# A decoder layer in one kernel: the next attention unit's scores, maxima and exponentials are issued ahead of this unit's projection tile, turns and transposes

## The chip, the core and the metric

The kernel runs on one core of a Trainium2 chip. The metric is the device time of one execution in microseconds (us); less is better. The engines are TensorE (PE; its weight loads are PEld), VectorE (DVE), ScalarE (ACT), GpSimd (POOL) and SyncE (SP, which issues most transfers). Each engine takes its instructions strictly in the order in which the program lists them and meets the others through semaphores.

## What is computed

One layer, 512 tokens of width 1024. Three groups of heads read the same normalised input; their outputs go through one output projection, and a two-level mixture of experts follows. Cut to what matters:

```
xn = rms_norm(x);  u = xn @ w_in                       # lru x, lru gate, q, k, v, memory q
y_lru  = rg_lru(u[lru x], u[lru gate])
s      = q[block, head, c] @ k[head, c].T / 8          # 4 heads, two halves c, causal
p      = softmax(s)[c=0] - lam * softmax(s)[c=1]
y_diff = rms_norm(p @ v)
y_mem  = softmax(mq @ mk.T / sqrt(128)) @ mv           # 4 heads, 256 memory rows
x      = x + concat(y_lru, y_diff, y_mem) @ w_out
x      = x + hier_moe(rms_norm(x))                     # top-1 group of 4, top-2 of its 8 experts
```

## The kernel before

Every engine walks through one list, `plan`, that `order_of_work` writes out; each takes from every entry what falls to it, so the list sets the order on all five. Nothing is scheduled by a tool. The stages are the input norm and its transposes, the LRU, the projections, the attention, and the experts, whose 32 weight sets (3 MB each) stream through six slots.

The attention is cut in 24 units, here numbered 0 to 23. Units 0 to 7 are the memory units m0 to m7 (a block of 128 queries, two heads, 256 keys). Units 8 to 23 are the causal units d0 to d15: block b = 0 to 3, in each four heads, with 128, 256, 384 and 512 keys. A unit has these entries (`m` or `d` ahead of the letter):

- `s`: TensorE makes the scores into a bank of `ps` (L1061 for m; L1086 for d, one bank for each of two halves), VectorE their maxima (L1438, L1439; for d L1448 to L1450 for each half).
- `e`: ScalarE's exponentials with their sums, out of `ps` into `e_sb` (tile `upper`; L834, L846).
- `dc` (d only): VectorE joins the two halves (L1456 to L1459).
- `t`: TensorE transposes the probabilities into a bank of `pt` (L991), and ScalarE copies them to `p_t` (tile `work`, L789).
- `v`: TensorE multiplies them with the values (L1075, L1097) into `po`. After the last head of a d block ScalarE squares the result (L768) and VectorE adds up (L1411).

Between these lie other pieces of work, one list for each unit (`fill`): units 0 to 3 have a k tile, 4 to 6 a q tile (each 24 matmuls at L1041), unit 7 none (the last q tile comes behind its values), 8 to 11 a v tile. From unit 12 the pieces are halves of the output projection, `wo` (8 matmuls at L1041), one ahead of the unit's transposes and, in most units, a second behind them. Units 15, 19 and 23 end with `xs` (squares of a finished row block, L855), 16 and 20 have as second piece only `x2` (8 transposes of `x_sb`, L991), and 17 and 21 have `lo` and `route` (router logits at L1111 into a bank of `ps`, then some 20 small VectorE instructions from L1485 on), 18 and 22 `weigh` (L1523 to L1533).

A `turn` transposes a scaled tile (L991 from `work`) into a bank of `pt`; ScalarE takes it out (`features`, L781). So `ps` and `pt` have two banks each. A use waits until the one two before it has been read:

```
n = uses[k]
if n >= 2:
    pe.wait_ge(*freed(n - 2))
```

For `ps` that is the exponential (or the logits' read), for `pt` ScalarE's copy or VectorE's read of `x2`. SyncE waits for the values of the last unit before it loads the first expert: `sync.wait_ge(pv_done, nm + len(diff_units))`, in `first_weights`.

Of the kernel before, what the change touches and what calls it, by code (L numbers as in the profile page):

```python
# [55 lines left out]
def build(nc, a, out):  # L56
# [8 lines left out]
    def order_of_work():  # L65

        plan = [('rs', 0), ('rs', 1), ('rt', 0), ('rs', 2), ('rt', 1), ('rs', 3), ('split_x', 0), ('rt', 2), ('split_x', 1),
                ('rt', 3), ('split_x', 2), ('split_w', 0), ('split_x', 3), ('split_w', 1),
                ('tile', 'lx', 0), ('split_w', 2), ('par', 0), ('rs', TB), ('tile', 'lx', 1), ('split_w', 3), ('conv', 0),
                ('rs', TB + 1), ('rt', TB), ('tile', 'lx', 2), ('split_w', 4), ('conv', 1), ('split_x', TB),
                ('rt', TB + 1), ('tile', 'lx', 3), ('split_w', 5), ('conv', 2), ('split_x', TB + 1),
                ('tile', 'lg', 0), ('split_w', 6), ('conv', 3), ('tile', 'lg', 1), ('split_w', 7), ('tile', 'lg', 2)]
        plan += [('split_c', 'mk', q) for q in range(QUARTERS)]
        plan.append(('tile', 'lg', 3))  # L80
        pending = []
        dense = ('mk', 'mq', 'mv', 'k', 'q', 'v')

        def last_tile(name, i):

            if name in dense[:-2] and i == (MB if name in ('mk', 'mv') else TB) - 1:
                plan.extend(('split_c', dense[dense.index(name) + 1], q) for q in range(QUARTERS))

        def tile(name, i):
            last_tile(name, i)  # L90
            plan.append(('tile', name, i))
            while pending:
                plan.append(('turn', *pending.pop()))
            if name in per_head:
                plan.append(('scale', name, i))
                pending.append((name, i))

        early = [('mk', 0), ('mk', 1), ('mq', 0), ('mq', 1), ('mq', 2), ('mq', 3), ('mv', 0), ('mv', 1)]
        for n, k in enumerate(early):
            if n < NF:  # L100
                plan += [('gate', 'ga', n), ('gate', 'gx', n)]
            if n == NF:
                plan.append(('lru_a',))
            if n == NF + 2:
                plan.append(('lru_b',))
            tile(*k)

        two = lambda c, b: [('tile', f'wo{c}', (b, h)) for h in range(2)]
        fill = [[('tile', name, b)] for name in ('k', 'q', 'v') for b in tb]
        q_last = fill.pop(2 * TB - 1)[0]  # L110
        fill.insert(7, [])
        wo = lambda c, b, h: ('tile', f'wo{c}', (b, h))
        fill += [two(0, 0), two(0, 1), two(2, 0), two(1, 0) + [('xs', 0)],
                 [wo(0, 2, 0), ('x2', 0)], [wo(0, 2, 1), wo(2, 1, 0), ('lo', 0), ('route', 0)],
                 [wo(2, 1, 1), wo(1, 1, 0), ('weigh', 0)], [wo(1, 1, 1), wo(0, 3, 0), ('xs', 1)],
                 [wo(0, 3, 1), ('x2', 1)], [wo(2, 2, 0), ('lo', 1), ('route', 1)],
                 [wo(2, 2, 1), wo(1, 2, 0), ('weigh', 1)], [wo(1, 2, 1), ('xs', 2)]]
        units = [('m', u) for u in range(len(mem_units))] + [('d', u) for u in range(len(diff_units))]
        plan += [('ms', 0), ('me', 0)]
        for n, (kind, u) in enumerate(units):  # L120
            f = fill[n]
            if kind == 'd':
                plan.append(('dc', u))
            if f:
                last_tile(*f[0][1:])
            plan += f[0:1]
            plan.extend(('turn', *k) for k in pending)
            pending.clear()
            if kind == 'd' and u % NF == 0 and u > 0:
                plan.append(('scale', 'yd', u // NF - 1))  # L130
                pending.append(('yd', u // NF - 1))
            plan.append((kind + 't', u))
            if n + 1 < len(units):
                k, v = units[n + 1]
                plan += [(k + 's', v), (k + 'e', v)]
            plan += f[1:]
            plan.append((kind + 'v', u))
            if f and f[0][1] in per_head:
                plan.append(('scale', *f[0][1:]))
                pending.append(f[0][1:])  # L140
            if kind == 'm' and u % 2 == 1:
                plan.append(('scale', 'ym', u // 2))
                pending.append(('ym', u // 2))
            if (kind, u) == ('m', len(mem_units) - 1):
                plan += [('split_c', 'v', q) for q in range(QUARTERS)]
                tile(*q_last[1:])
        plan += [wo(2, 3, 0), ('x2', 2), ('scale', 'yd', TB - 1), ('turn', 'yd', TB - 1), wo(2, 3, 1), ('lo', 2)]
        plan += [('route', 2), ('weigh', 2)] + two(1, 3) + [('xs', 3), ('x2', 3), ('lo', 3), ('route', 3), ('weigh', 3)]
        return plan

    plan = order_of_work()
    lru_tiles = [('lx', f) for f in range(NF)] + [('lg', f) for f in range(NF)]
    dense = ('mk', 'mq', 'mv', 'k', 'q', 'v')
# [1624 lines left out]
```

## Time and profile before

| | |
|---|---|
| median of 3 runs | 650.32 us (649.11 to 651.48) |
| the profiled execution | 649.27 us, span 647.5 us |
| mean granted TensorE clock | 0.966 of full speed |
| busy: PE, PEld, DVE, ACT, POOL | 559.0, 333.4, 284.2, 167.7, 111.4 us |
| units 0 to 23 (first transposes to last values) | 145.3 to 348.9 us |
| expert stream | from 348.9 us; 412 GB/s from 430 to 600 us |

The profile comes from one execution; its times are us from the start of the span. A gap behind an instruction in square brackets is idle time of its engine just before it, with what ended it. Ends of matmuls are modelled and lap over the next start by 0.07 to 0.25 us, so that spacings are read from start to start.

### The profile page before, as it was taken

To read this page: it belongs to the slowest core of one execution; us is meant where nothing else is said; L and a number is where in the kernel's file an instruction comes from. 1 tells how busy PE (TensorE), PEld (TensorE's weight loads), DVE (VectorE), ACT (ScalarE), POOL (GpSimd) and SP (SyncE) were. 2 spreads that over 40 slices of the span, in tenths; PEclk is the share of its full clock that TensorE was granted. 3 is DMA by queue.
4 is the path that set the end of the run, shared out by engine and by line. 5 is a ranking of instruction groups with operands and counts; after the bars stand their busy time and mean duration, and the time that the engine had idled before them with its cause. 6 is when DMAs were issued, how large, how long until landed. Compare 5 with 4: busy or idle time off the path is not lost.

```text
span 647.5 us, 7082 instructions
## 1 busy us (share of the span) xinstructions
PE 559.0 (86%) x2527; PEld 333.4 (51%) x2527; DVE 284.2 (44%) x666; ACT 167.7 (26%) x329; POOL 111.4 (17%) x155
## 2 busy tenths in 40 slices
PE   3499999879999999999988958999999788887773
PEld 2378777658777764445554654444443333333321
DVE  4668643873624435467765643222222222211233
ACT  5243556632635232231322200101010000000010
POOL 2710032232221100010101010231122111110005
PEclk9999999979999999999989958999999998999987
DMA  8863240330300616000003997999999999999974
GB/s 307 298 275 131 99 161 0 131 130 1 127 4 2 259 53 272 1 1 32 1 34 127 398 399 272 389 413 413 412 412 414 413 410 414 409 414 413 402 306 165
DMA packets 44007, 150.77 MB, mean 233 GB/s; under 512 B 7205, under 2 KB 7368, under 8 KB 39870
## 3 DMA queue, kind: packets, MB, share of 16 engines
q1 hardware_dynamic: 38222, 137.70, 54.5%
q0 software_dynamic: 4592, 8.36, 3.4%
q10 hardware_dynamic: 1152, 4.19, 1.6%
q8 instruction: 22, 0.36, 0.2%
q14 instruction: 19, 0.16, 0.1%
HBM read 142.15 MB, written 16.25 MB: 245 GB/s over the span
## 4 chain that ended last, share of the span: by engine, by line
SPq 23%; PE 13%; DMA 6%; issue 4%; DVE 2%; POOL 1%; ACT 1%; POOLq 0%; ACTq 0%; DVEq 0%
SPq L528 18%; SPq L532 5%; PE pa L1229 4%; PE pa L1041 4%; PE po L1256 2%; DMA act_t<-in_w_expert_down 1%; DMA y_scratch<-gates_w,idx 1%; DMA xn_scratch<-act_t 1%; DMA work<-xn_scratch,idx 1%; DMA ring<-y_scratch 1%; POOL x_sb L729 1%; PE pt L1215 1%; PE pt L991 1%; PE ps L1111 1%; PE po L1097 1%
## 5 line engine op out<-in xcount | busy, mean ns | idle before, releaser
L1229 PE MATMUL pa<-upper,work 128*64 128x512 f32 x176 | 80.1, 603 | 15.9 <-DMA ring<-in_w_expert_up 9.4
L1041 PE MATMUL pa<-ring,upper 128*128 128x512 f32 x192 | 87.5, 599 | 0.0
L1229 PE MATMUL pa<-ring,work 128*64 128x512 f32 x256 | 80.1, 601 | 6.0 <-DMA ring<-in_w_expert_up 6.0
L1041 PE MATMUL pa<-ring_r 128*128 128x512 f32 x160 | 63.3, 396 | 0.0
L1675 DVE SCALAR_TENSOR_TENSOR memq<-memq,gw,pa 128x256 f32<-128x256 f32 x16 | 7.7, 480 | 121.6 <-ACT memq L939 121.6
L1229 PEld LDWEIGHTS pa<-upper,work 128*64 128x64 f32 x176 | 23.5, 139 | 69.3 <-issue 54.0
L1041 PE MATMUL pa<-x_sb_r,ring_r 128*128 128x512 f32 x128 | 53.6, 419 | 5.1 <-DVE ring_r L1579 5.1
L1041 PEld LDWEIGHTS pa<-ring,upper 128*128 128x128 f32 x192 | 34.9, 192 | 39.3 <-issue 39.3
L1041 PE MATMUL pa<-x_sb_r,act_t_r 128*128 128x512 f32 x128 | 50.8, 397 | 0.0
L1041 PE MATMUL pa<-ring_r,memq_r 128*128 128x512 f32 x128 | 41.7, 402 | 7.7 <-DVE act_t_r L1573 7.7
L1256 PE MATMUL po<-ring,memq 128*64 128x512 f32 x128 | 43.5, 642 | 2.6 <-DMA ring<-in_w_expert_down 2.6
L1256 PE MATMUL po<-upper,memq 128*64 128x512 f32 x88 | 41.7, 618 | 3.2 <-DMA ring<-in_w_expert_down 1.9
L685 POOL TENSOR_TENSOR carrier<-half_neg 1x1 f32<-1x1 f32 x31 | 9.6, 309 | 193.0 <-ACT gates_w L955 176.4
L939 ACT ACTIVATE memq<-pa 128x256 f32<-128x256 f32 x16 | 6.1, 383 | 141.3 <-PE pa L1229 141.3
L1229 PEld LDWEIGHTS pa<-ring,work 128*64 128x64 f32 x256 | 24.5, 138 | 29.7 <-issue 24.8
L991 PE MATMUL pt<-ident,upper 128*128 128x128 f32 x120 | 22.3, 318 | 16.9 <-DVE upper L1313 8.8
L1229 PE MATMUL pa<-act_t,work 128*64 128x512 f32 x80 | 35.8, 595 | 0.0
L1041 PEld LDWEIGHTS pa<-ring_r 128*128 128x128 f32 x160 | 30.7, 192 | 6.8 <-issue 1.0
L1685 DVE COPY gates_w<-po 128x512 f32<-128x512 f32 x15 | 10.4, 691 | 52.6 <-PE po L1256 52.6
L1041 PEld LDWEIGHTS pa<-ring_r,memq_r 128*128 128x128 f32 x128 | 24.8, 194 | 13.3 <-issue 8.0
L1411 DVE TENSOR_REDUCE st<-work 128x4 f32<-128x512 f32 (+1 forms) x18 | 12.3, 684 | 43.2 <-ACT work L768 43.2
L1041 PEld LDWEIGHTS pa<-x_sb_r,ring_r 128*128 128x128 f32 x128 | 24.7, 193 | 11.3 <-issue 6.6
(233 smaller groups left out, 958.6 us busy)
## 6 DMA issues: line engine op xcount, KB each, us to landing
ring<-in_w_expert_down SPq DMA_DIRECT2D x16, 1024.0 KB, 18.4
ring<-in_w_expert_gate SPq DMA_DIRECT2D x32, 512.0 KB, 16.4
ring<-in_w_expert_up SPq DMA_DIRECT2D x32, 512.0 KB, 18.0
ring<-in_w_in SPq DMA_DIRECT2D x6, 2048.0 KB, 8.3
upper<-in_w_expert_gate SPq DMA_DIRECT2D x22, 512.0 KB, 14.4
upper<-in_w_expert_up SPq DMA_DIRECT2D x22, 512.0 KB, 16.6
upper<-in_w_expert_down SPq DMA_DIRECT2D x11, 1024.0 KB, 16.4
ring<-in_w_out SPq DMA_DIRECT2D x3, 2048.0 KB, 8.8
```

The source lines that it names most:

```text
L528: sync.dma_start(slots[e % SLOTS][:, m * w + o:m * w + o + w // 2], v[e][:, o:o + w // 2]).then_inc(gate_up_in[e // 2 % RING][h], 16)
L532: sync.dma_start(slots[e % SLOTS][:, 2 * w:3 * w], wd_v[e]).then_inc(down_in[e // 2 % RING], 16)
L685: pool.tensor_tensor(carrier[0:1, i:i + 1], half_neg[0:1, 0:1], half_neg[0:1, 0:1], ALU.mult).then_inc(carried[i], 1)
L729: ins = pool.tensor_tensor(x_sb[:, b, :], x_sb[:, b, :], res[:, b, c, :], ALU.add)
L991: last = pe.transpose(dst[0:src.shape[1], o:o + src.shape[0]], src, ident[0:src.shape[0], 0:src.shape[0]])
L1041: last = pe.matmul(dst[:, :], x, y, start=(i == 0), stop=(i == len(pairs) - 1))
L1097: last = pe.matmul(po[(TB + b) % 2][:, h * HD:(h + 1) * HD], p_t[:, (nm + u) % 2, t * P:(t + 1) * P], v_sb[:, t, h * HD:(h + 1) * HD], sta ...
L1229: last = pe.matmul(pa[u][half, :].rearrange("p (w f) -> p w f", w=2), x_t[:, u, k, half], expert_gu(2 * p + s)[:, :, k, :], start=(k == 0) ...
L1256: last = pe.matmul(po[h][half, :], h_t[:, u, i, half], expert_d(2 * p + s)[:, i, h * 512:(h + 1) * 512], start=(i == 0), stop=(i == 1))
L1411: dve.tensor_reduce(st[:, 0, n, 0:g], sq[:, n % 2, :].rearrange("p (g d) -> p g d", g=g), AX, ALU.add).then_inc(ss_ready, 1)
L1675: dve.scalar_tensor_tensor(h_sb, silu, gw[:, p % LISTS, :], pa[p % 2][:, FE:2 * FE], ALU.mult, ALU.mult).then_inc(h_ready, 1)
L1685: dve.tensor_copy(y_sb[:, 512:1024], po[1][:, :]).then_inc(y_copied1, 1)
```

## The change

For each unit the next unit's `s` and `e` move up: from behind this unit's transposes `t` to ahead of its first piece of work (only `dc` of this unit stays ahead of them). All five engines follow, as they read the same list.

```diff
@@ order_of_work, the loop over units @@
             f = fill[n]
             if kind == 'd':
                 plan.append(('dc', u))
+            if n + 1 < len(units):
+                k, v = units[n + 1]
+                plan += [(k + 's', v), (k + 'e', v)]
             if f:
                 last_tile(*f[0][1:])
             plan += f[0:1]
...
                 plan.append(('scale', 'yd', u // NF - 1))
                 pending.append(('yd', u // NF - 1))
             plan.append((kind + 't', u))
-            if n + 1 < len(units):
-                k, v = units[n + 1]
-                plan += [(k + 's', v), (k + 'e', v)]
             plan += f[1:]
             plan.append((kind + 'v', u))
```

The number and kind of instructions stay; no transfer is added or taken away, and no semaphore's condition is changed.

On TensorE, at the end of a memory unit (here unit 4; L991 from `work` are turns, from `upper` the unit's transposes, L1075 its values, L1061 scores, L1041 the next projection tile):

```order
 L991 MATMUL pt<-ident,work 128x128 x8
 L991 MATMUL pt<-ident,upper 128x128 x4
+L1075 MATMUL po<-memq,work 128x128 x4
 L1061 MATMUL ps<-memq 128x256 x2
-L1075 MATMUL po<-memq,work 128x128 x4
 L1041 MATMUL pa<-x_sb_r,ring_r 128x512
```

The scores stood between the transposes and the values that need the transposes; now the values follow the transposes at once, and the scores behind them belong to one unit further on.

On ScalarE, at units 7 and 8 (L834 exponentials of m, L846 of d, L781 a turn's features, L789 the copy of transposed probabilities, L882 the splitting of the v weights, L805 the copy of a v tile):

```order
 L789 ACTIVATE work<-pt 128x512
-L834 ACTIVATE upper,rs<-ps,nb 128x256 x2
-L781 ACTIVATE upper<-pt,cols 128x4x128
-L789 ACTIVATE work<-pt 128x512
 L846 ACTIVATE upper,rs<-ps,nb 128x128 x2
+L781 ACTIVATE upper<-pt,cols 128x4x128
+L789 ACTIVATE work<-pt 128x512
 L882 ACTIVATE memq_r<-ring 128x1024 x4
```

The exponentials of unit 8 stood behind the features and the copy of unit 7; now they stand ahead of both.

On ScalarE, at units 15 to 17 (L856 ends the row squares, L768 squares a finished block):

```order
 L856 ACTIVATE cnt<-st_in 128x1
 L768 ACTIVATE work<-po 128x512
+L846 ACTIVATE upper,rs<-ps,nb 128x384 x2
 L789 ACTIVATE work<-pt 128x384
 L846 ACTIVATE upper,rs<-ps,nb 128x384 x2
 L781 ACTIVATE upper<-pt,cols 128x4x128
 L789 ACTIVATE work<-pt 128x384
-L846 ACTIVATE upper,rs<-ps,nb 128x384 x2
```

The copy of unit 16's probabilities (the first L789) stood right behind L768; now the two exponentials of unit 17 lie between.

## Rows read from the trace of the kernel before

**Rows 1.** Page, 40 slices of 16.2 us: busy tenths, clock, DMA share.
```profile
PE   3499999879999999999988958999999788887773
PEclk9999999979999999999989958999999998999987
DMA  8863240330300616000003997999999999999974
```
**Rows 2.** Waits of SyncE's queue: total us, times, longest.
```profile
SPq L528 <- PE po L1097: 108.1, 1, 108.1
```
**Rows 3.** Timeline, TensorE ahead of the units and in unit 0: start, us.
```profile
118.68 0.66 PE L991 MATMUL pt<-ident,work 128*128 128x128 f32 x4 [2.15 <-DVE work L1405]
137.39 0.77 PE L1041 MATMUL pa<-x_sb_r,ring_r 128*128 128x512 f32 x1 [4.49 <-DVE ring_r L1579]
```
**Rows 4.** Timeline, unit 4: transposes, scores, copy, values.
```profile
182.23 0.63 PE L991 MATMUL pt<-ident,upper 128*128 128x128 f32 x4 [0.81 <-ACT upper L781]
182.70 1.03 PE L1061 MATMUL ps<-memq 128*128 128x256 f32 x4
182.90 0.60 ACT L789 ACTIVATE work<-pt 128x512 f32<-128x512 f32 x1 [0.33 <-PE pt L991]
183.64 1.13 PE L1075 MATMUL po<-memq,work 128*128 128x128 f32 x8
```
**Rows 5.** Timeline, unit 7, PE, ACT and DVE.
```profile
203.19 0.66 PE L991 MATMUL pt<-ident,work 128*128 128x128 f32 x4 [0.55 <-DVE work L1405]
203.88 0.69 ACT L781 ACTIVATE upper<-pt,cols 128x512 f32<-128x512 f32 x1 [0.30 <-PE pt L991]
204.22 0.49 PE L1086 MATMUL ps<-upper 64*128 64x128 f32 x4
205.10 1.16 PE L1075 MATMUL po<-memq,work 128*128 128x128 f32 x8 [0.39 <-ACT work L789]
206.31 0.37 ACT L846 ACTIVATE upper<-ps,nb 128x128 f32<-128x128 f32 x1 [0.26 <-DVE nb L1450]
```
**Rows 6.** Timeline, unit 8.
```profile
216.53 0.35 DVE L1459 SCALAR_TENSOR_TENSOR upper<-upper,rr 128x128 f32<-128x128 f32 x1
218.16 0.68 ACT L781 ACTIVATE upper<-pt,cols 128x512 f32<-128x512 f32 x1
219.15 0.46 PE L1097 MATMUL po<-upper,work 128*128 128x128 f32 x2 [0.56 <-ACT work L789]
```
**Rows 7.** Timeline, unit 12, its transposes.
```profile
244.46 0.44 PE L991 MATMUL pt<-ident,upper 128*128 128x128 f32 x2 [0.88 <-DVE upper L1459]
```
**Rows 8.** Timeline, units 15 and 16: maxima, joining, transposes, copy.
```profile
271.30 0.30 DVE L1448 TENSOR_TENSOR ps<-ps,cmask 128x128 f32<-128x128 f32 x1 [0.30 <-PE ps L1086]
273.40 0.58 ACT L846 ACTIVATE upper<-ps,nb 128x384 f32<-128x384 f32 x1 [0.32 <-DVE nb L1450]
279.44 0.62 DVE L1459 SCALAR_TENSOR_TENSOR upper<-upper,rr 128x384 f32<-128x384 f32 x1
280.12 0.55 PE L991 MATMUL pt<-ident,upper 128*128 128x128 f32 x3 [1.34 <-DVE upper L1459]
280.75 0.49 ACT L789 ACTIVATE work<-pt 128x384 f32<-128x384 f32 x1 [2.84 <-PE pt L991]
281.44 1.16 PE L991 MATMUL pt<-ident,x_sb 128*128 128x128 f32 x8
```
**Rows 9.** Timeline, units 20 and 21.
```profile
317.46 0.65 PE L991 MATMUL pt<-ident,upper 128*128 128x128 f32 x4 [0.21 <-DVE upper L1459]
328.73 2.39 PE L1111 MATMUL ps<-wr,act_t 128*128 128x40 f32 x16 [2.20 <-ACT upper L846]
```
**Rows 10.** Windows: length, busy PE, PEld, DVE, ACT, POOL, clock, DMA share, GB/s.
```profile
146.00:206.00 60.00, 56.04 (x308) 46.00 (x307) 23.53 (x43) 25.21 (x59) 12.84 (x14) 1.00 0.10 36
330.00:332.00 2.00, 2.00 (x12) 2.00 (x11) 0.74 (x5) 0.00 (x0) 0.00 (x0) 0.52 0.65 262
332.00:334.00 2.00, 2.00 (x8) 1.30 (x8) 1.75 (x12) 0.21 (x1) 0.00 (x0) 0.63 0.00 0
```

## The prediction

> **What bounds the kernel now.** First the page's slices [rows 1]: TensorE is at nine tenths or more almost throughout slices 9 to 21 (146 to 356 us), which hold the attention, with the DMA engines mostly idle; from slice 22 on they are near full and stay so to the end. So there are two regimes, and the question is what ties them. The waits of SyncE's queue tell it [rows 2]: it stands still for 108.1 us until the last attention unit's values are done, and only then loads the first expert. The stream has no slack behind that point, so what the attention gains or loses before its last values comes out at the end one for one. Units 0 to 23 run from 145.3 to 348.9 us and TensorE's order is fixed, so I read its timeline for every place where it stood still. Over the 24 units it waits some 11.6 us in all, in pieces of 0.3 to 2.2 us; that is the most that a better order could give, apart from what the clock does.
>
> **What is removed, added, moved.** No instruction and no transfer is added or dropped, and SyncE's own list does not change. Two things change. The scores leave their place between a unit's transposes and its values. And on ScalarE and VectorE the next unit's exponentials and maxima now stand ahead of this unit's copy of transposed probabilities.
>
> *Cover lost, units 0 to 6.* In unit 4 the transposes end near 182.86, ScalarE's copy (0.60) at 183.50, the values start at 183.64 [rows 4]. Between them TensorE made the scores, 1.03 long of which 0.16 lies under the next start: 0.87 of useful work exactly where the values had to wait anyway. Moved away, the wait of 0.8 to 0.9 is bare while the 0.87 is paid elsewhere, where a tile of 5.7 follows and nothing was waited for. Seven units are alike (one row stands for them): 7 x 0.87 = **+6.1**. If the copy came sooner without the scores beside it, it would be less; but its start is set by the end of the transposes, not by the scores, so I take the whole.
>
> *The same, units 9 to 11.* There the scores are short: two units lose 0.42 and unit 11, with 256 keys, 0.63: **+1.5**.
>
> *Unit 7* has no tile of its own. Its scores now start at about 202.5, right behind unit 6's values. VectorE's second maximum and ScalarE's second exponential follow 2.1 behind a score's start as now (204.22 to 206.31 [rows 5]), but VectorE is first held by the scaling of the q tile, so the exponential ends near 205.05. Only then come the turn's features and the copy; from the features' start to the values it takes 1.22 (203.88 to 205.10). So the values start at 206.3 and not 205.1: **+1.2**, although the 0.55 wait ahead of the turn goes.
>
> *Unit 8.* VectorE ends the joining at 216.88 [rows 6] and now goes on with unit 9's maxima, 1.6 for two halves of 128 keys (of the 2.1 in rows 5, 0.5 is the scores'); ScalarE's exponentials end at 219.05. Behind them queue the copy of the v tile (0.6), the features (0.68) and the probabilities (0.3). Values at 220.65 instead of 219.15: **+1.5**.
>
> *Units 16 and 20.* Their only work between transposes and values is `x2`, and it needs both banks of `pt`; the second is the one that this unit's copy must empty. Joining in unit 16 ends at 280.06 and cannot come sooner, as it waits for the square of the block before [rows 8]. From the first maximum to the second exponential's start it takes 2.10 (271.30 to 273.40), the exponential 0.67, the copy 0.5: the bank is free at about 283.4, where the copy now ends near 281.24. The second half of `x2` starts at 283.45. Now it starts half a microsecond behind 281.44, at 281.95, with the same scores done ahead of it in either order: **+1.5**. The gain of unit 16's own 1.34 wait, of which the moved scores cover 0.85, is in this. Unit 20 has 512 keys (2.3 for the maxima, 0.8, 0.6): the same working gives **+1.6**, its 0.21 wait [rows 9] included. Units 12 to 15, 17 to 19 and 21 to 22 have a tile of 3.4 or the logits of 1.9 as cover for the late copy; I put nothing there.
>
> *Gained.* In unit 0 TensorE waits 4.49 for the k weights [rows 3], a wait set by VectorE's scans ahead of the splitting; unit 1's scores fall in it: **-0.9**. Unit 12's wait of 0.88 [rows 7] goes whole, since the exponentials no longer hold up the block's square. Unit 18 has a like wait of 0.88, which ends when the routing lets VectorE join; 0.85 of scores cover it. Together **-1.75**. In unit 21 the logits wait 2.20 for the bank of `ps` that the exponential just issued must free [rows 9]; with a tile in between it is free in time: **-2.2**.
>
> Sum without the clock: 6.1 + 1.5 + 1.2 + 1.5 + 1.5 + 1.6 - 0.9 - 1.75 - 2.2 = **+8.55**.
>
> *The clock.* After the 2.20 wait the granted clock falls to the lower level, 1.2 instead of 2.4 GHz, and stands at 0.52 and 0.63 over the next 4 us [rows 10]: 2 x 0.48 + 2 x 0.37 = 1.7 of full-speed work lost, which goes with the wait. But the change makes four waits of about its length, in units 7 (2.3), 8 (2.0), 16 (2.3) and 20 (1.9), each at 1.7 if the clock falls. From none to four: 0 to +6.8. I take one: of the two waits of such a length in this trace the 2.20 was followed by a fall, and the 2.15 ahead of the units [rows 3] was not (the clock's digit for 113 to 130 us is nine [rows 1]), and only two of the four are longer. The two cancel.
>
> TensorE: Matmul & The Clock Gate, section "A second HAM failure mode: psum-queue depth-cycling", of the Trainium skill says that frequent short pauses between groups of matmuls can make the clock swing between its levels. The trace speaks against it at this spacing: from 146 to 206 us TensorE has pauses of up to 1.0 every unit and the clock is granted at 1.00 [rows 10]. By the row the bare waits of 0.8 cost no clock; by the rule they would, which is the third rival below.
>
> So 649.27 + 8.55 = 657.8 for an execution like the profiled one, which lies 1.05 below the median of 650.32; forecast **658.5 us**.
>
> **The rivals.**
> - *Only cover is lost.* If the exponentials are always through before the copy is due, units 7, 8, 16 and 20 cost about -0.1, 0.4, -0.55 and 0.1, not 5.8 in all, and no new long wait fells the clock (-1.7): 8.55 - 5.95 - 1.7 = +0.9, about 651. For it: TensorE's tiles are long. Against it: rows 8 show no slack on VectorE at the joining, and nothing starts it sooner.
> - *Faster.* The deeper lookahead would decide if ScalarE's copy did not set the start of the values: then the 6.1 and 1.5 are nil, and of 11.6 of waits the gains of 4.85 and the clock's 1.7 stay, less something in units 16 and 20: about 642 to 646. It decides from the point where the copy lands less than 0.2 behind the transposes; rows 4 show 0.64.
> - *The clock falls at most new waits.* Three or four times 1.7, or a swing through the memory units: 658.5 + 4, about 662 to 664.
> - *Nothing is seen at the end*, since the stream hides it: the whole change would be eaten after 348.9. Rows 2 speak against it: the first load itself waits. 650.
>
> **How the numbers follow.** Forecast as worked out 0.64, only cover 0.13, clock 0.10, faster 0.07, nothing 0.06. The forecast's own range is 655 to 662 (one clock fall fewer or more, and half of the lost cover of one kind). The range for 8 in 10 takes in most of the clock's case and part of the second: **652.5 to 663**. Within 0.3% is 1.95 us, about what a measurement of this kernel can tell; "only cover" lies near that border and is split between same and slower. Faster 0.08, same 0.10, slower 0.82.
>
> **What the profile after would show.** Right: TensorE waits of 0.7 to 0.9 "by ACT L789" ahead of L1075 in each memory unit; one of about 2 ahead of the values in units 7 and 8; a wait on ScalarE's L789 in the middle of `x2` in units 16 and 20; no wait at unit 21's logits and none at unit 12's transposes; last values near 357, and a stretch from there to the end as long as now (298.6). Wrong: if the values start less than 0.5 behind the transposes, if ScalarE's copies in units 16 and 20 come ahead of the exponentials' end, or if the clock falls in the memory units. A wait that I have overlooked would most likely stand on VectorE in units 17 to 22, whose list is now joined more tightly to ScalarE's.

## The result, and the profile after

| | before | after |
|---|---|---|
| median | 650.57 us (649.11 to 651.48, 4 runs) | 657.13 us (656.39 to 658.43, 4 runs) |
| profiled execution, span | 649.27, 647.5 us | 656.39, 654.6 us |
| mean granted clock | 0.966 | 0.956 |
| last attention unit's values start | 347.70 us | 353.43 us |

The changed kernel is slower: ratio 1.0112, 95% interval 1.0090 to 1.0134, so +6.6 us by the medians. Forecast were 658.5 us, a cost of 8.2 over the median then shown (650.32).

The page after, slices against [rows 1]:

```profile
PE   3599999879887999989998968999999878877773
PEclk9599999899999999999999957999999899999988
DMA  8863330330300607000002997999999999999973
```

The regimes are the same: TensorE through the attention, the DMA engines from slice 22 on (counted from 0). The clock's 5 in slice 2 (16 to 33 us) changes nothing that follows: unit 0's k tile starts at 137.32, before at 137.39. What differs lies mostly in the attention. The wait of SyncE's queue that ties the two is still there, against [rows 2] (columns: total us, times, longest):

```profile
SPq L528 <- PE po L1097: 104.3, 1, 104.3
```

From the start of the last values to the end of the span it is 299.8 us before and 301.1 after. So 5.7 of the span's 7.0 us (647.52 to 654.56) come ahead of that point, and 1.3 behind it.

The waits of TensorE after, from 143 to 355 us (columns as above):

```profile
PE po L1075 <- ACT work L789: 9.4, 8, 2.2
PE po L1097 <- ACT work L789: 4.5, 5, 1.4
PE pt L991 <- ACT work L789: 3.7, 2, 2.1
```

The values of all eight memory units (L1075) and of five causal ones (L1097), and both `x2` (L991 waiting for `work`), now wait for ScalarE's copy of the probabilities: 17.6 us in 15 waits. The same view of before, over the same units, has 3.4 us in six waits on that copy (four, 2.0 in all, in the causal units, and two, 1.4 in all, in the memory units). It also has 5.5 on VectorE's joining (3.3) and on the exponential at the logits (2.2), which are no longer there after. From the view of before:

```profile
PE pt L991 <- DVE upper L1459: 3.3, 4, 1.3
PE ps L1111 <- ACT upper L846: 2.2, 1, 2.2
PE po L1097 <- ACT work L789: 2.0, 4, 0.8
```

The timeline after, at the places of [rows 3] to [rows 9] (start, length, engine, instruction, in brackets the idle time just before and its releaser):

```profile
137.32 0.47 PE L1041 MATMUL pa<-x_sb_r,ring_r 128*128 128x512 f32 x1 [2.95 <-DVE ring_r L1579]
139.45 0.50 PE L1041 MATMUL pa<-x_sb_r,ring_r 128*128 128x512 f32 x1 [0.50 <-DVE ring_r L1579]
...
175.35 1.16 PE L1075 MATMUL po<-memq,work 128*128 128x128 f32 x8 [1.88 <-ACT work L789]
...
184.93 0.60 ACT L789 ACTIVATE work<-pt 128x512 f32<-128x512 f32 x1 [0.32 <-PE pt L991]
185.67 1.13 PE L1075 MATMUL po<-memq,work 128*128 128x128 f32 x8 [0.78 <-ACT work L789]
...
208.42 0.37 ACT L846 ACTIVATE upper<-ps,nb 128x128 f32<-128x128 f32 x1 [0.26 <-DVE nb L1450]
208.78 0.68 ACT L781 ACTIVATE upper<-pt,cols 128x512 f32<-128x512 f32 x1
209.35 0.60 ACT L789 ACTIVATE work<-pt 128x512 f32<-128x512 f32 x1
210.00 1.16 PE L1075 MATMUL po<-memq,work 128*128 128x128 f32 x8 [2.15 <-ACT work L789]
...
226.71 0.46 PE L1097 MATMUL po<-upper,work 128*128 128x128 f32 x2 [1.40 <-ACT work L789]
...
253.79 0.38 PE L991 MATMUL pt<-ident,upper 128*128 128x128 f32 x2
...
290.84 0.48 ACT L789 ACTIVATE work<-pt 128x384 f32<-128x384 f32 x1
291.37 0.71 PE L991 MATMUL pt<-ident,x_sb 128*128 128x128 f32 x4 [2.08 <-ACT work L789]
...
329.17 0.72 PE L991 MATMUL pt<-ident,x_sb 128*128 128x128 f32 x4 [1.63 <-ACT work L789]
...
336.18 1.88 PE L1111 MATMUL ps<-wr,act_t 128*128 128x40 f32 x16
```

The row at 185.67 is the bare wait of unit 4, forecast between 0.7 and 0.9. The row at 175.35 is that of unit 3, and it is more than twice as long: before, it waited 1.02 already, because ScalarE still splits weights (L882) and squares (L768) ahead of its copy, and the 0.87 of lost cover came on top. Around 209 ScalarE is busy without a pause: the exponential of unit 8 ends, then come the features and the copy, and TensorE's values of unit 7 start as the copy ends. 253.79 (unit 12's transposes) and 336.18 (the logits) have no bracket any more.

The clock, in windows of the profile after (length, busy PE, PEld, DVE, ACT, POOL, granted clock, DMA share, GB/s):

```profile
138.00:144.00 6.00, 5.50 (x26) 4.15 (x25) 5.20 (x7) 2.78 (x8) 0.31 (x1) 1.00 0.32 125
210.00:212.00 2.00, 2.00 (x11) 1.82 (x12) 0.69 (x1) 0.75 (x1) 0.00 (x0) 0.79 0.04 8
212.00:214.00 2.00, 2.00 (x6) 1.54 (x6) 1.66 (x2) 2.00 (x3) 0.00 (x0) 0.50 0.00 0
214.00:216.00 2.00, 2.00 (x9) 1.63 (x8) 2.00 (x3) 1.15 (x2) 0.00 (x0) 0.86 0.00 0
290.00:294.00 4.00, 2.63 (x15) 1.79 (x16) 3.79 (x10) 1.05 (x3) 0.00 (x0) 1.00 0.00 0
```

Between 138 and 360 us it fell once: behind unit 7's wait of 2.15, and not behind unit 16's of 2.08 or unit 3's of 1.88. The fall made the q tile behind it (210.91 to 218.23) 7.32 long where before it took 5.70 (206.02 to 211.72).

Piece by piece: each measured figure is by how much the spacing between two starts grew from before to after. Where a scores block lies between the two starts in one order only, its length is taken off. With the rest named below they add up to 5.7.

| place | forecast | measured |
|---|---|---|
| unit 0's k tile and before | -0.9 | -2.3 |
| covers of units 0 to 5 | +5.2 | +5.25 |
| units 6 and 7 | +2.1 | +1.9 |
| clock behind unit 7 | (one fall) +1.7 | +1.6 |
| unit 8 | +1.5 | +1.0 |
| units 9 to 11 | +1.5 | +2.0 |
| unit 12 | -0.9 | -1.1 |
| unit 16 | +1.5 | +1.0 |
| unit 18 | -0.85 | -1.0 |
| unit 20 | +1.6 | +1.5 |
| logits' wait and the clock behind it | -3.9 | -4.0 |

The rest, some -0.1, is spread over the units between.

### The profile page after: what moved, and what is told of

The parts are those of the page before. It is cut to its first block, busy times and chain, and to the rows that moved or that the text cites. A ratio compares the mean times of both kernels' runs of the same rounds, so it can differ in the third digit from the quotient of the medians.

```text
span 654.6 us, 7078 instructions
## 1 busy us (share of the span) xinstructions
PE 559.9 (86%) x2527; PEld 334.2 (51%) x2527; DVE 283.3 (43%) x666; ACT 166.5 (25%) x329; POOL 111.5 (17%) x155
## 4 chain that ended last, share of the span: by engine, by line
PE 48%; SPq 23%; DVE 8%; issue 7%; DMA 7%; ACT 5%; POOL 2%; POOLq 0%; ACTq 0%; DVEq 0%
PE pa L1041 32%; SPq L528 18%; SPq L532 5%; PE pa L1229 4%; PE pt L991 3%; PE po L1256 2%; PE ps L1086 2%; DMA act_t<-in_w_expert_down 1%; PE po L1097 1%; PE po L1075 1%; DVE act_t_r L1573 1%; DMA y_scratch<-gates_w,idx 1%; DVE ring_r L1579 1%; DMA ring<-y_scratch 1%; DMA work<-xn_scratch,idx 1%
## 5 line engine op out<-in xcount | busy, mean ns | idle before, releaser
L1229 PE MATMUL pa<-upper,work 128*64 128x512 f32 x176 | 83.1, 622 | 15.8 <-DMA ring<-in_w_expert_up 7.9
L1229 PE MATMUL pa<-ring,work 128*64 128x512 f32 x256 | 83.0, 613 | 7.0 <-DMA ring<-in_w_expert_up 7.0
L1041 PE MATMUL pa<-ring,upper 128*128 128x512 f32 x192 | 87.4, 599 | 0.0
L1041 PE MATMUL pa<-ring_r 128*128 128x512 f32 x160 | 63.6, 397 | 0.0
L1041 PE MATMUL pa<-x_sb_r,ring_r 128*128 128x512 f32 x128 | 54.4, 425 | 3.9 <-DVE ring_r L1579 3.9
L1041 PEld LDWEIGHTS pa<-ring,upper 128*128 128x128 f32 x192 | 34.6, 190 | 41.1 <-issue 41.1
L1041 PE MATMUL pa<-x_sb_r,act_t_r 128*128 128x512 f32 x128 | 51.1, 399 | 0.0
L1041 PE MATMUL pa<-ring_r,memq_r 128*128 128x512 f32 x128 | 42.1, 406 | 8.0 <-DVE act_t_r L1573 8.0
L1256 PE MATMUL po<-ring,memq 128*64 128x512 f32 x128 | 41.8, 613 | 1.9 <-DMA ring<-in_w_expert_down 1.9
L1041 PEld LDWEIGHTS pa<-ring_r 128*128 128x128 f32 x160 | 30.7, 192 | 7.0 <-issue 1.0
L846 ACT ACTIVATE upper<-ps,nb 128x128 f32<-128x128 f32 (+3 forms) x32 | 16.9, 528 | 66.1 <-DVE nb L1450 48.5
L991 PE MATMUL pt<-ident,upper 128*128 128x128 f32 x120 | 21.3, 305 | 13.1 <-DVE upper L1313 8.7
L1041 PEld LDWEIGHTS pa<-ring_r,memq_r 128*128 128x128 f32 x128 | 25.1, 196 | 13.7 <-issue 8.4
## 6 DMA issues: line engine op xcount, KB each, us to landing
ring<-in_w_expert_gate SPq DMA_DIRECT2D x32, 512.0 KB, 16.2
upper<-in_w_expert_up SPq DMA_DIRECT2D x22, 512.0 KB, 16.2
```

Source lines behind the costliest of these rows:

```text
L846: act_e.activation(e_sb[:, u % 2, c, 0:n], ps[PS[('sd', u, c)] % 2][:, 0:n], ACT.Exp, bias=nb[:, i:i + 1], scale=QK_DIM ** -0.5, accum_out ...
L991: last = pe.transpose(dst[0:src.shape[1], o:o + src.shape[0]], src, ident[0:src.shape[0], 0:src.shape[0]])
L1041: last = pe.matmul(dst[:, :], x, y, start=(i == 0), stop=(i == len(pairs) - 1))
L1229: last = pe.matmul(pa[u][half, :].rearrange("p (w f) -> p w f", w=2), x_t[:, u, k, half], expert_gu(2 * p + s)[:, :, k, :], start=(k == 0) ...
L1256: last = pe.matmul(po[h][half, :], h_t[:, u, i, half], expert_d(2 * p + s)[:, i, h * 512:(h + 1) * 512], start=(i == 0), stop=(i == 1))
```

## The experiments

All are timed against the kernel before, run beside them, and the ratio stands with its 95% interval. Six of the ten do nothing but set, unit by unit, where the next unit's `s` and `e` stand. The lists are written short here. A unit n in EARLY has them ahead of its first piece of work (the change), one in MID has `s` ahead of its transposes and `e` behind them, and all others have both behind the transposes (before):

```diff
+            ahead = [(k + 's', v), (k + 'e', v)]        # of units[n + 1]
+            if n in EARLY: plan += ahead
             plan += f[0:1]
...
+            if n in MID: plan += ahead[:1]
             plan.append((kind + 't', u))
+            if n in MID: plan += ahead[1:]
+            if n not in EARLY + MID: plan += ahead
             plan += f[1:]
```

**The causal units alone.**

```diff
-EARLY = 0 to 22                      # after
+EARLY = 7 to 22; MID = none
```

> The changed kernel, but in units 0 to 6 the next unit's scores, maxima and exponentials go back behind the transposes; from unit 7 on they stay ahead. Theory (two costs: scores no longer cover the copy, 0.87 in each of seven memory units, less the 0.9 that unit 1's scores save in unit 0's wait for weights; and exponentials ahead of the copy in units 7, 8, 16, 20): 5.2 us come back, less about 1 where the order changes over, as unit 8's scores then follow unit 7's at once and wait for their bank: about 653. The bare waits of 0.7 to 1.9 ahead of L1075 are gone in units 0 to 6. Rival (only the exponentials ahead of the copy cost): about 657, no change. Rival (the clock alone): no move beyond 1.7 either way, by the granted clock.

Measured 651.29 us against 650.64, ratio 1.0016 (0.9997 to 1.0035), about 1.0 us slower by the ratio and not clear of zero; 653 was expected. The waits of units 8, 16 and 20 are where they were (1.40, 2.08, 1.62). Unit 7's is shorter, its scores wait 0.58 for a bank instead, and the clock stays up behind it:

```profile
204.04 0.49 PE L1086 MATMUL ps<-upper 64*128 64x128 f32 x2 [0.58 <-ACT upper L834]
206.98 1.16 PE L1075 MATMUL po<-memq,work 128*128 128x128 f32 x8 [1.44 <-ACT work L789]
```

**The memory units alone.**

```diff
-EARLY = 0 to 22
+EARLY = 0 to 6; MID = none
```

> The other half alone: ahead in units 0 to 6, behind the transposes, as in the kernel before, from unit 7 on. Theory: the kernel before plus 5.2: about 655.8. With it the two halves give the whole: the second half (units 7 to 22) is worth +1.5 or so in sum, as its costs (1.2 + 1.5 + 1.5 + 1.5 + 1.6) and its gains (0.9 + 0.9 + 2.2 and a clock fall) nearly cancel. Rival (exponentials ahead of the copy are the whole cost): about 650.6, as before.

Measured 654.61 us, ratio 1.0059 (1.0041 to 1.0078), 3.8 us slower; 655.8 was expected. TensorE's waits on the copy in units 0 to 6 are those of the changed kernel (0.69 to 0.93, in unit 0 1.25, and in unit 3 1.88, where before had 1.0 already), and the logits wait 2.20 as before. The halves together make 4.9 us and the whole 7.3 by its ratio. In the profiles, from the start of unit 0's k tile to unit 7's values, they add up: the stretch grew by 3.4 here, by 1.5 with the causal units alone, and by 5.0 in the whole. Behind unit 7 the whole has the clock's fall, 1.6, and neither half has one there. The other 0.8 is within the intervals. So most of the cost lies in the memory units.

**The copy ahead of the exponentials on ScalarE.** This is the changed kernel on TensorE and VectorE. On ScalarE alone, in units 7, 8, 16 and 20, the next unit's exponentials go behind this unit's copy. What they find there is the same.

```diff
+act_plan = list(plan)                                  # ScalarE walks this one
+for n in (7, 8, 16, 20):
+    act_plan.remove(('de', n - 7))
+    act_plan.insert(act_plan.index(('mt', n) if n < 8 else ('dt', n - 8)) + 1, ('de', n - 7))
```

> The changed kernel, but on ScalarE alone, in units 7, 8, 16 and 20, the exponentials of the next unit stand behind this unit's copy of its probabilities instead of ahead of it; all other engines as changed. Theory: the waits of 2.15 (unit 7), 1.40 (8), 2.08 (16) and 1.63 (20) fall to 0.8, 1.0, 0.3 and 0.3, in all 4.5 less some 0.3 where the scores then wait for a later exponential: about 652.8, and a clock fall less in executions where the wait of unit 7 caused one. Rival (VectorE's maxima or the transposes' late input set these waits, not ScalarE's order): no change, 657.

Measured 650.57 us, ratio 0.9998 (0.9982 to 1.0014): the four swaps give back 6.6 us of medians, 2.2 more than expected. Unit 7 and unit 16 in its timeline:

```profile
208.49 0.59 ACT L789 ACTIVATE work<-pt 128x512 f32<-128x512 f32 x1
209.13 1.16 PE L1075 MATMUL po<-memq,work 128*128 128x128 f32 x8 [0.83 <-ACT work L789]
209.31 0.38 ACT L846 ACTIVATE upper<-ps,nb 128x128 f32<-128x128 f32 x1
...
286.28 0.49 ACT L789 ACTIVATE work<-pt 128x384 f32<-128x384 f32 x1 [2.84 <-PE pa L1041]
286.82 0.71 PE L991 MATMUL pt<-ident,x_sb 128*128 128x128 f32 x4 [0.19 <-ACT work L789]
```

The copy now runs ahead of the exponential, and the waits go from 2.15 to 0.83 (unit 7), 1.40 to 0.98 (unit 8), 2.08 to 0.19 (unit 16) and 1.63 to 0.30 (unit 20): 5.0 us. With unit 7's wait the clock's fall went as well, 1.6, which is about what the sum of 652.8 had left out. This shows the mechanism of those four terms: it is the order on ScalarE, not the work on it. What is left, the covers lost and the waits gained, comes to nothing, as in the rival "only cover is lost", which put such a kernel at 651.

**The logits' gain alone.**

```diff
-EARLY = 0 to 22
+EARLY = 21, 22; MID = none
```

> The kernel before, with the next unit's scores and exponentials ahead only in units 21 and 22. Theory: the wait of 2.20 ahead of the logits goes, and with it the clock fall behind it in those executions that have one (1.7 each); at the changeover unit 22's scores wait 1.2 for their bank: 1.0 to 2.7 less than before, about 648.8. Rival (the logits' wait only moves, into the values or the next tile): 650.6. With mixed at 645.9 this says how much of its gain is this one place.

Measured 646.84 us against 651.02, ratio 0.9927 (0.9908 to 0.9945), 3.6 to 6.0 us faster and thus more than expected. The logits (at 328.38) no longer wait, but the scores of unit 22 meet a bank that is not yet free, and take 2.25 where they take 1.13 when nothing holds them:

```profile
321.79 2.25 PE L1086 MATMUL ps<-upper 64*128 64x512 f32 x4
```

From unit 20's transposes to the last values it is 30.24 us before (317.46 to 347.70) and 27.67 here (317.97 to 345.64): 2.6 gained. That is about the 2.20 of the wait and the 1.7 of the clock less 1.1 for the bank. What the runs gain above 2.6 is not located. The profiled execution, 648.06, is the slowest of the six and the one with the lowest granted clock (0.954, the others up to 0.972), so it need not show what the others gained.

**The parts that paid, put together.** Where unit 12 and unit 18 wait for VectorE's joining, the scores ahead of the transposes cover it; with the exponentials behind the transposes the copy is not held up.

```diff
-EARLY = 0 to 22
+EARLY = 21, 22; MID = 12 to 19
```

> A version meant to take the gains without the costs. Units 0 to 11 and 20: as in the kernel before. Units 12 to 19: the next scores stand just ahead of this unit's transposes, behind its projection piece, and the exponentials behind the copy. Units 21 and 22: ahead of everything, as changed. Theory: unit 12's wait of 0.88 falls by 0.6, unit 16's 1.34 by 0.85 less 0.3 at the second half of its x2, unit 18's 0.88 by 0.85, unit 21's 2.20 goes less about 1 for a bank still held at the changeover, and with it the clock fall where there was one: 3 to 4 below the kernel before, about 647. Rival (such waits are taken up elsewhere): 650.6. Every us that the last values come earlier shows at the end, if the stream has no slack.

Measured 645.89 us, ratio 0.9915 (0.9896 to 0.9934). The logits wait no more, nor do the transposes of unit 18, and unit 12's wait of 0.88 is down to 0.25. Unit 16's of 1.34 [rows 8] is down to 0.50, and its `x2` waits no more than 0.2 for the copy:

```profile
279.24 0.55 PE L991 MATMUL pt<-ident,upper 128*128 128x128 f32 x3 [0.50 <-DVE upper L1459]
...
319.51 0.29 PEld L1086 LDWEIGHTS ps<-upper 64*128 64x128 f32 x2 [0.82 <-ACT upper L846]
```

The second row is the bank's wait inside unit 22's scores. It is the same price as in the run before, and it is left.

**With the k tile's wait filled too.** Unit 0 has a wait of 4.49 [rows 3], and the scores of unit 1 fit in it.

```diff
-EARLY = 21, 22
+EARLY = 0, 21, 22
```

> The version mixed, with unit 1's scores ahead of unit 0's k tile besides. Theory (a score block inside the wait for the k weights both fills 0.9 of it and leaves it short enough that the clock is not taken down over the tile behind it, worth 1.4 more; the values of unit 0 then wait 1.27): 1.0 less than mixed, about 644.9. Rival (the clock falls there whatever is done): 0.4 more than mixed, about 646.3; the granted clock over 137 to 143 us decides.

Measured 643.99 us, ratio 0.9888 (0.9872 to 0.9905): 7.3 us faster than before, and the lowest median of all kernels here, though its interval laps over that of mixed.

```profile
138.62 0.47 PE L1041 MATMUL pa<-x_sb_r,ring_r 128*128 128x512 f32 x1 [2.65 <-DVE ring_r L1579]
```

Set against mixed, the k tile starts 1.3 later in this profile (138.62 and 137.33), and the last values start at the same time (342.25 and 342.23). From the tile's start to the last values the stretch is 1.3 shorter. How much of the 1.9 between the medians is unit 0's is not settled by this.

**The change without its unit 0.**

```diff
-EARLY = 0 to 22
+EARLY = 1 to 22; MID = none
```

> The changed kernel with only unit 1's scores and exponentials put back behind unit 0's transposes. Theory: the wait for the k weights grows from 2.95 + 0.5 to about 4, the clock falls over the k tile, which takes 8 instead of 6.5, and unit 0's values no longer wait 1.27: 1.0 more than the changed kernel, about 658.2. Rival (no link between this block and the clock): 0.4 less, about 656.7, with the clock at 1.00 over 137 to 143 us in the profile.

Measured 657.84 us, ratio 1.0109 (1.0084 to 1.0133), the same as the changed kernel's 1.0112. So unit 0's part shows in no difference, though the 1.0 us that was expected would fit into these intervals too. The profile has a wait of 3.84 ahead of the k tile, and a granted clock of 0.56 from 138 to 144 us. It also has two falls that the profile after lacks, behind unit 3's wait of 1.88 and unit 16's of 2.08, and none behind unit 7's 2.15:

```profile
137.81 0.76 PE L1041 MATMUL pa<-x_sb_r,ring_r 128*128 128x512 f32 x1 [3.84 <-DVE ring_r L1579]
```

**Work that does nothing, in the same wait.** The kernel before, with unit 0's score matmuls issued twice into the same banks. The second pass repeats the first, so nothing that is computed changes.

```diff
@@ mem_scores @@
-for i in (0, 1):
+for i in (0, 1, 0, 1) if u == 0 else (0, 1):
```

> The kernel before in its own order, but unit 0's score matmuls are issued twice, into the same bank with the same result, so that TensorE does one useless block of 0.9 in its wait for the k weights. Theory (in the five profiles with unit 1's scores in this wait the k tile behind it took 6.5, in the five without 8.0 to 8.4 with the clock at the lower level; it is the work in the wait that keeps the clock up, not what work it is): the wait falls to about 3, the clock stays at 1.00 over 137 to 143 us, the tile takes 6.5, and the kernel is 1.5 faster than before although it does more: 649.5. Rival (the clock goes by something else that the new order changes): wait 3, tile 8.0, time as before, 651.

Measured 650.78 us against 650.84, ratio 0.9994 (0.9977 to 1.0011). The time was missed, while the clock did what was expected:

```profile
100.78 0.69 DVE L1405 TENSOR_TENSOR work<-pa,st 128x512 f32<-128x512 f32 x1 [1.41 <-POOL st L622]
...
133.76 1.89 PE L1061 MATMUL ps<-memq 128*128 128x256 f32 x8
...
138.34 0.47 PE L1041 MATMUL pa<-x_sb_r,ring_r 128*128 128x512 f32 x1 [2.69 <-DVE ring_r L1579]
```

The granted clock from 138 to 144 us is 1.00 and the k tile 6.5 long instead of 8.0, with a wait of 0.52 in mid-tile for VectorE's next splitting. The tile starts 0.95 later than in [rows 3], but the doubled scores are not why: it still waits 2.69 for VectorE, and VectorE's work was 0.92 behind long before them, at 100.78, where the profile of before has

```profile
99.86 0.69 DVE L1405 TENSOR_TENSOR work<-pa,st 128x512 f32<-128x512 f32 x1 [1.41 <-POOL st L622]
```

Over the twelve profiles this instruction starts between 99.74 and 101.06, so it is a spread between executions. From it to unit 0's transposes it is 45.4 us in before and 43.9 here: the profile does show 1.5 gained. The medians do not (the interval just reaches -1.5), and the mean granted clock is 0.959 over these twelve executions and 0.959 over the 23 of before. In this profile the fall behind the logits is longer by about as much as the k tile gained; whether that is so in most executions is open.

**One unit further ahead.** `s` and `e` of unit n + 2 stand where before has those of unit n + 1, behind the transposes (behind the values in units 17 and 21), and units 0 and 1 start ahead of the loop. The exponentials should then never be what anything waits for.

```diff
+ahead = [(k + x, v) for k, v in units[n + 2:n + 3] for x in 'se']
 plan.append((kind + 't', u))
+plan += (ahead + f[1:] + [(kind + 'v', u)]) if n not in (17, 21) else (f[1:] + [(kind + 'v', u)] + ahead)
```

> Lookahead kept, cover given back: unit 1's scores are made ahead of all units, and in every unit the scores, maxima and exponentials of the unit after the next stand right behind this unit's transposes (in units 17 and 21 behind its values), so that they lie between transposes and values as in the kernel before, and the exponentials stand behind the copy. Against the changed kernel only these places differ. Theory (not the lookahead cost time, but the lost cover and the exponentials ahead of the copy): the bare waits ahead of the values go, unit 12's and unit 18's waits and unit 21's wait for the logits' bank stay away, unit 16's 1.34 and unit 20's 0.2 are back: the kernel before less 0.9 (unit 0) less 1.4 (the clock that holds over unit 0's tile) less 0.9, 0.85, 2.2 and a clock fall in some executions: about 643.5. Rival (reading ahead itself costs, by more work between a score and its use): at or above the changed kernel, 657.

Measured 648.68 us against 651.02, ratio 0.9954 (0.9938 to 0.9970). Faster than before, but 5 us short of what was expected. Around unit 18's joining:

```profile
297.85 0.15 DVE L1450 TENSOR_SCALAR nb<-mx 128x1 f32<-128x1 f32 x1
298.82 0.62 DVE L1459 SCALAR_TENSOR_TENSOR upper<-upper,rr 128x384 f32<-128x384 f32 x1
299.49 0.55 PE L991 MATMUL pt<-ident,upper 128*128 128x128 f32 x3 [1.82 <-DVE upper L1459]
```

VectorE takes the maxima of a unit two further on and only then joins this one, for which TensorE stands still. Such waits at the transposes are 5.8 us in all (0.89, 1.08, 1.82 and 1.84 in units 12, 16, 18 and 22, and a small one), where before has 3.3. Behind the 1.82 the clock fell (length, busy PE, granted clock, DMA share, GB/s):

```profile
302.00:304.00 2.00, 2.00 (x4) 0.50 0.03 8
```

One part did what was expected. The scores lie again between transposes and values, and the waits of the values of units 0 to 6, 7.3 us after, are 1.8 (0.42, 1.02 and 0.36 in units 0, 3 and 6; before has the 1.02 alone). So those waits come from the cover that was lost, not from scoring ahead as such.

**The same, joined sooner.** For five units `s` and `e` go behind the next unit's joining, so that VectorE joins first.

```diff
-BEHIND = (17, 21)
+BEHIND = (11, 15, 17, 19, 21)        # in these, behind the next unit's dc
```

> The version two_ahead, but where VectorE has other work between, the scores, maxima and exponentials of the unit after the next do not stand ahead of the next unit's joining: those of units 13, 17, 19, 21 and 23 come behind the joining of units 12, 16, 18, 20 and 22. Theory (two_ahead missed its forecast because VectorE's maxima stood ahead of the joining, so that units 18 and 22 waited 1.82 and 1.84 and unit 12 still 0.88, and one of these waits took the clock down): unit 12's wait goes, those of 18 and 22 fall by the 2.1 and 2.3 of the maxima to nothing, no clock fall in the attention; less 0.4 of cover lost in unit 11 and perhaps 1 of waits for a bank behind units 12 and 16: about 645. Rival (the waits of 18 and 22 come from the routing alone): 648.7 as two_ahead.

Measured 648.57 us against 650.84, ratio 0.9975 (0.9962 to 0.9988): no gain over the last, and missed again. The waits at the transposes are gone but for 0.3, and the scores now wait for a bank of `ps` (0.45 to 1.24 in three units, 2.8 in all):

```profile
300.07 2.02 PE L1086 MATMUL ps<-upper 64*128 64x512 f32 x4 [1.24 <-ACT upper L846]
```

A causal unit takes both banks. Scores two units ahead can't start before the exponentials of the unit between have been made, whatever the place in the list. With two banks this depth only chooses where to wait. That more banks would free it wasn't tried.

## Why the prediction was right, and where it was not

*What bounds, and that it comes out one for one.* Right, with an uncertainty that I had not stated. Over the twelve profiled executions the stretch from the start of the last values to the end is 298.8 to 302.8 us long, and it does not follow the change (302.8 for mixed, 298.8 for two_ahead_join, 299.3 for unit0_late). What makes it vary is open. In the profile after it added 1.3 of the 7.0. I had forecast it as long as now. The last values were forecast to be done near 357, and were at about 354.6 (1.2 behind their start of 353.43).

*Cover lost in the memory units.* Right in place, and in size for the sum, +5.25 for six units; but the units are not alike, and one row could not stand for them. Unit 4, whose row I had read, grew by 0.57 only: its bare wait is 0.78, but the wait ahead of its transposes fell from 0.81 to 0.53. Unit 0 grew by 1.15 (wait 1.27), as unit 1's exponentials there stand ahead of the copy; the four others by 0.86 to 0.90. That the two misses cancel is luck. And unit 3's wait became 1.88, as long as those for which I feared for the clock, and I had not named it. The copy did not come sooner without the scores beside it, and that decides against "faster", which needed it within 0.2 of the transposes: it starts as they end, at 184.93, and ends at 185.53.

*Units 7 and 20.* Right, with waits of 2.15 and 1.63 where 2.3 and 1.9 were forecast, and ScalarE's order as the cause, which the swap of copy and exponentials shows.

*Unit 8 and unit 16*, each 1.5 forecast and 1.0 measured. The cause is right, as the swap shows, and the size failed in the chain from the joining to the copy. In unit 8 the second exponential starts 1.5 behind the end of the joining (223.39 to 224.87) where I had 1.8. ScalarE's copy of the v tile, features and probabilities, added up as 1.6, take 1.34 from the first start to the last end (225.23 to 226.57), as they lap over each other. In unit 16 two things fell short by about 0.25 each. The joining ends at 288.26 and the copy at 291.32, 3.06 later against 3.34 in my sum. And the joining, of which I said that it "cannot come sooner", ends 5.08 behind the start of unit 15's values where before it took 5.33:

```profile
223.04 0.35 DVE L1459 SCALAR_TENSOR_TENSOR upper<-upper,rr 128x128 f32<-128x128 f32 x1
225.23 0.59 ACT L805 ACTIVATE upper<-pa 128x512 f32<-128x512 f32 x1
226.28 0.29 ACT L789 ACTIVATE work<-pt 128x128 f32<-128x128 f32 x1
...
287.64 0.62 DVE L1459 SCALAR_TENSOR_TENSOR upper<-upper,rr 128x384 f32<-128x384 f32 x1
288.31 0.55 PE L991 MATMUL pt<-ident,upper 128*128 128x128 f32 x3
290.27 0.58 ACT L846 ACTIVATE upper<-ps,nb 128x384 f32<-128x384 f32 x1 [0.32 <-DVE nb L1450]
```

The transposes at 288.31 have no bracket: unit 16's wait of 1.34 is gone, as counted.

*Units 9 to 11*, 1.5 forecast, 2.0 measured. The waits on the copy are 0.74 in each, where before had 0.32, 0.32 and none: 1.6, as forecast. The other 0.4 is in the spacing of blocks that now follow each other in another order, a little over 0.1 a unit. I had counted nothing for that.

*Unit 0.* This is the step that failed most: I counted 0.9 for the scores and no clock. [Rows 3] show its wait of 4.49; the clock behind it I had not looked at. It is 1.00 in the window of after shown above, and before it was

```profile
138.00:144.00 6.00, 6.00 (x19) 4.73 (x18) 4.50 (x5) 2.30 (x5) 0.38 (x1) 0.64 0.25 97
```

so that the k tile is now 6.5 long and was 8.0. Over the twelve profiles the clock there is 1.00 in all seven with one more block of scores in the stretch ahead of the tile, and 0.56 to 0.64 in all five without. What it is worth in time is less clear than the profiles say: unit0_late against after and scores_twice against before give nothing, mixed_unit0 against mixed 1.9 us with intervals that overlap.

*Unit 12, unit 18, the logits.* Right: with the clock behind the logits -5.65 forecast, -6.1 measured.

*The clock.* One fall expected among four new long waits, and one came, behind the longest (2.15). That was partly luck. The new waits of 1.8 us or more are three and not four, and one of them is unit 3's (1.88), while units 8 and 20 stayed at 1.40 and 1.63. In all profiles together there are fourteen waits of 1.8 to 2.2 us within the units, and seven were followed by a fall. The three at the logits, all 2.20, were all followed by one. By length, 2.15 was followed by a fall once and once not, 2.08 once and twice not, 1.88 once and three times not, 1.82 once, and 1.84 not. So "I take one" was low for the four waits that I had in mind, where half would be two. That no fall followed the 2.15 ahead of the units, which I had set against it, was an accident of that execution: from 118 to 126 us the granted clock was 1.00 in the profile before and 0.59 to 0.79 in all eleven others. Two cases were too few to take a rate from.

The rule of "TensorE: Matmul & The Clock Gate", section "A second HAM failure mode: psum-queue depth-cycling", of the Trainium skill that I had put against the row does not come out here: with bare waits of 0.69 to 1.88 in units 0 to 6, one each unit, the granted clock from 146 to 206 us is 1.00 in the profile after. That is a better test than the one in the prediction, which spoke of pauses in every unit, while before only four of the seven have one (0.53 to 1.02). One other profile qualifies it: in unit0_late the clock fell once there, behind unit 3's 1.88, and the same window has 0.97. That is a single fall and no swing. So it came out as forecast from the rows.

*The sum.* 8.55 was forecast for the span and 7.0 measured, of which 5.7 ahead of the last values. (657.8 and the 1.05 up to the median make 658.9; for the last step to 658.5 I gave no working.) The terms missed by -1.4 at unit 0 (the clock), -0.5 and -0.5 at units 8 and 16, +0.5 at units 9 to 11. They nearly all err to one side, which the +1.3 behind the last values partly hides.

## What to carry to other kernels

Work that stands between a producer and the consumer that waits for it is cover: before it is moved, read whether the place it leaves has a wait as long as itself. On an engine with an in-order queue, issuing the next unit's work sooner puts it ahead of whatever TensorE is about to wait for, here a copy of 0.3 to 0.6 us; the lookahead should be set engine by engine and place by place, and only where the trace shows a wait that it fills. With two banks, issuing further ahead moved the wait from the data to the bank.

## What the runs showed of the hardware that I had not expected

- A small amount of work inside a long wait of TensorE went with a clock that stayed at its upper level: with one more block of scores (some 0.9 us) ahead of the k tile and a wait of 2.65 to 2.95 behind it, the granted clock over 138 to 144 us was 1.00, and without the block, with a wait of 3.66 to 4.49, it was 0.56 to 0.64. The two kernels two units ahead, where the wait was 1.25 and 1.27, belong to the first. That the block may be useless work is shown by scores_twice; whether it is the work or the shorter wait that counts was not separated.
- Within the units, of the waits between 1.8 and 2.2 us seven were followed by a fall and seven were not, and the same wait at the same instruction (2.15, 2.08, 1.88) could do either from one profile to the next; those of 1.63 or less never were. Six of the seven falls took a stretch of about 3.4 us, at 1.2 instead of 2.4 GHz, and cost 1.6 to 1.7 us. The seventh, behind the logits in scores_twice, lasted about 6.8 us (328 to 336, with 0.67 and 0.62 in the first and last 2 us):

```profile
330.00:332.00 2.00, 2.00 (x11) 2.00 (x11) 0.50 (x3) 0.00 (x0) 0.00 (x0) 0.50 0.58 238
332.00:334.00 2.00, 2.00 (x8) 1.48 (x8) 1.75 (x12) 0.00 (x0) 0.00 (x0) 0.50 0.00 0
```
- A faster TensorE brings less where another engine paces its input: the k tile at full speed took 6.5 us instead of 8.0, with a wait of 0.50 us in the middle for VectorE's splitting.
